# A weight chunk fetched in two halves around a pair of token rows, and eight sums of squares placed at other units

## The chip, the cores and the metric

The kernel runs on all 8 cores of one Trainium2 chip. Each core has its own engines: PE (matrix multiply, with its weight loads shown apart as PEld), DVE (vector), ACT (scalar), POOL, and SP, which here issues every DMA in one queue. The eight cores run the same program on eight slices of the sequence and exchange nothing. The metric is the device time of the slowest core, in microseconds.

## The reference, cut to what matters

One encoder layer over 512 positions of 2048 channels, in float32:

```python
h = rmsnorm(x, norm1_g)
u = h @ w_in                                   # 2048 -> 5120 columns
a_out = silu(layernorm(dwconv31(glu(u[..., :2048]))))
b_out = dilated_attention(u[..., 2048:])       # q, k, v; 8 heads, 3 patterns
x = x + concat([a_out, b_out]) @ w_out
h2 = rmsnorm(x, norm2_g)
x = x + (silu(g) * v) @ w_down                 # [g | v] = dwconv3(h2 @ w_up), 2 x 5632 columns
```

The change touches only how the first rmsnorm and the first columns of `u` are reached: the token rows, the first chunks of `w_in`, and the mean of x squared. Every core owns 64 output positions, but needs keys and values of all 512.

## The kernel before, in words

**Splitting.** Float32 operands are cut into a high and a low part, and a product is three matmuls: high x high, low x high, high x low. ACT writes the high part (`w_high`, line 502, a copy that rounds), DVE the low part (`w_low`, line 789, a subtraction). PE can use a weight only after both.

**Chunks and units.** The weights stream through in chunks of 128 x 2048 elements (1 MB) in the order that `chunk_plan` gives. A chunk is two units, u = 2c and 2c + 1, each a half of 128 x 1024. Five units of `w_high` and `w_low` are kept (`SPLITS = 5`), so `split_high(u)` waits until PE is done with unit u - 5. ACT and DVE run four units ahead of PE (`LEAD = 4`): in the pass for unit u of the big loop they split unit u + 4. The raw chunks lie in four slots at this stage, so chunk c + 4 is fetched when both halves of chunk c are split.

**The first units.** Chunks 0, 1, 4, 7 hold key columns and are multiplied with all 512 tokens: a unit is 24 matmuls into `acc`. Chunks 2, 3, 5, 6 hold value and gate columns of the convolution group for the core's own 96 tokens: a unit is 6 matmuls into `side`. So units 2, 3, 8, 9, 14, 15 are long ones, and 4 to 7 and 10 to 13 short ones. Units 2 and 3 come from chunk 1, units 8 and 9 from chunk 4, units 10 and 11 from chunk 5, units 14 and 15 from chunk 7.

**The tokens.** The token rows come in eight pairs of 128 x 512 tiles (0.5 MB each pair), the first four into `x_first`, the others into `x_raw`. For each, ACT writes `h_high` and DVE `h_low` (line 806). ACT squares each pair into `x_squares`, and DVE adds the pairs up (line 798, `add_squares`); PE turns the sum into the means at unit 16 (`X_STATS`). `h_low` lies over `x_raw` in memory, so DVE's `x_low` of a pair in `x_raw` also waits until ACT has squared that pair.

**The order around the change** is written out by hand, in tables that say in which unit's pass a step stands:

```python
X_SPLIT = (None, None, None, None, 3, 3, 8, 9)   # x_high / x_low of pair 4, 5, 6, 7
X_SQUARE = {2: (0, 1), 8: (2,), 9: (3,)}         # ACT: squares of the first four pairs
X_ADD, X_STATS = {8: (1, 4), 9: (5, 6), 12: (2,), 14: (7, 3)}, 16
```

Within a pass DVE does first the `x_low` of that unit, then `split_low(u + 4)`, then the sums of that unit. Each engine runs its instructions in program order, so what stands first holds up what stands behind.

SP fetches in the order parameters, pair 0, first half of chunk 0, pair 1, second half, pairs 2 and 3, chunks 1, 2, 3, pairs 4 and 5, chunk 4 (once chunk 0 is split), pairs 6 and 7, constants, parameters, chunk 5 (once chunk 1 is split), and so on.

Of the kernel before, what the change touches and what calls it, by code (L numbers as in the profile page):

```python
# [48 lines left out]
HALF = KC // 2 * NCOL  # L49
# [36 lines left out]
CHUNKS = down_end(GROUPS - 1)  # L86
# [97 lines left out]
def hybrid_encoder_layer(nc, x_t, x_rows, w_in, w_out, w_up, w_down, params, consts, out):  # L184
    plan, slots = chunk_plan(), slot_plan()
    with ExitStack() as ctx:
        def sem(name):
            return ctx.enter_context(nc.semaphore(name))
# [125 lines left out]
        def raw(c):  # L314
            return raw_slots[slots[c][0]]
# [27 lines left out]
        gain_in, params_in, const_in, res_in = sem("gain_in"), sem("params_in"), sem("const_in"), sem("res_in")  # L343
        x_in = [sem(f"x_in{k}") for k in range(DT // 2)]
        first_in = sem("first_in")
        last_in, tables_ready, zeros_ready = (sem(n) for n in ("last_in", "tables_ready", "zeros_ready"))
        w_arrived = [sem(f"w_arrived{k}") for k in range(SLOTS)]
        w_high_ready, w_low_ready, unit_done = sem("w_high_ready"), sem("w_low_ready"), sem("unit_done")
        x_squared, x_added, h_high_ready, h_low_ready = (sem(n) for n in (
# [40 lines left out]


        X_SPLIT = (None, None, None, None, 3, 3, 8, 9)
        X_SQUARE = {2: (0, 1), 8: (2,), 9: (3,)}
        SQUARED = (0, 1, 4, 5, 6, 2, 7, 3)
        X_ADD, X_STATS = {8: (1, 4), 9: (5, 6), 12: (2,), 14: (7, 3)}, 16
        ADDED = sum(X_ADD.values(), ())
        K_OUT = 17
        GLU_END = [unit_after("gate", j) for j in range(2)]
# [34 lines left out]
        def _(sp):  # L433
            def fetch(c):
                stage, _, kg, n = plan[c]
                slot, _, before = slots[c]
                w = {"out": w_out, "down": w_down, "up_gate": w_up, "up_value": w_up}.get(stage, w_in)
# [21 lines left out]
                if c == 0:  # L459
                    for half, arrived in enumerate((first_in, w_arrived[slot])):  # L460
                        cols = slice(HALF * half, HALF * (half + 1))
                        fetch_x(half)
                        sp.dma_start(raw(c)[:, cols], w[kg, n][:, cols]).then_inc(arrived, 16)
                elif c == CHUNKS - 1:

                    sp.dma_start(raw(c)[:, 0:HALF], w[kg, n][:, 0:HALF]).then_inc(last_in, 16)
                    sp.dma_start(raw(c)[:, HALF:], w[kg, n][:, HALF:]).then_inc(w_arrived[slot], 16)
                else:
                    sp.dma_start(raw(c)[:], w[kg, n]).then_inc(w_arrived[slot], 16)
# [5 lines left out]

            sp.dma_start(par[:, 0:P_G2], params[:, 0:P_G2]).then_inc(gain_in, 16)
            fetch(0)
            for pairs, chunks in (((2, 3), (1, 2, 3)), ((4, 5), (4,)), ((6, 7), ())):
                for pair in pairs:
                    fetch_x(pair)  # L480
                for c in chunks:
                    fetch(c)
# [15 lines left out]
        def _(act):  # L498
# [5 lines left out]
            def split_high(u):  # L504

                if u >= UNITS:
                    return
                c, half = u // 2, u % 2
                if u == UNITS - 2:
                    act.wait_ge(last_in, 16)  # L510
                elif half == 0 or c == CHUNKS - 1:
                    act.wait_ge(w_arrived[slots[c][0]], arrivals(c))
                if u >= SPLITS:

                    act.wait_ge(unit_done, u - SPLITS + 1)
                activate(w_high[:, u % SPLITS, :], raw(c)[:, HALF * half:HALF * (half + 1)], ACT.Copy
                         ).then_inc(w_high_ready, 1)
# [110 lines left out]
            for j in range(KC):  # L628
# [5 lines left out]
                    act.wait_ge(w_arrived[slots[0][0]] if j else first_in, 16)  # L634
                cols = slice(NCOL * (j % 2), NCOL * (j % 2 + 1))
                activate(w_high[:, j // 2, cols], raw(0)[:, NCOL * j:NCOL * (j + 1)], ACT.Copy).then_inc(w_high_ready, 1)
            x_high(2)
            x_high(3)
            for u in range(2, LEAD):
                split_high(u)  # L640

            for u in range(UNITS):
# [126 lines left out]
        def _(dve):  # L769
# [174 lines left out]
            for j in range(KC):  # L944
                if j % 2 == 0:
# [3 lines left out]
                dve.wait_ge(w_high_ready, j + 1)  # L949
                v.tensor_tensor(w_low[:, j // 2, cols], raw(0)[:, NCOL * j:NCOL * (j + 1)],  # L950
                                w_high[:, j // 2, cols].bitcast(F32), ALU.subtract).then_inc(w_low_ready, 1)
            for j in range(4, 8):
                x_low(j)
            for u in range(2, LEAD):
                split_low(u)

            for u in range(UNITS):
# [438 lines left out]
```

## Time and profile before

| What | us |
|---|---|
| runs: median (all three) | 711.89 (711.39, 711.89, 743.23) |
| profiled execution | 708.29 |
| span of its slowest core (core 7) | 706.5 |
| spans of the eight cores | 700.9 to 706.5 |
| PE busy / DVE busy / ACT busy on core 7 | 672.8 / 587.5 / 554.1 |

The span runs from the first to the last instruction of a core; the profiled execution's own time is 1.8 us more than the longest span. The profile follows the slowest core, core 7. A busy PE counts a matmul from issue to its modelled end (0.39 us), while the next is issued 0.23 us later, so "idle" in a row is counted from the modelled end.

### The profile page before, as it was taken

The page shows a single profiled execution, that of the slowest core. Times are in us where ns is not written, and L with a number is a line of the kernel's source. Part 1 is how long each engine was busy: PE and PEld are TensorE (multiplying, and loading weights), DVE is VectorE, ACT ScalarE, POOL GpSimd, SP SyncE. Part 2 cuts the span into 40 slices and gives each one's busy share as a digit, 9 for nine tenths or more (in the row PEclk, how much of TensorE's full clock was granted, in tenths as well). Part 3 has the DMA queues.
Part 4 walks back from the last instruction along what each step waited for, and adds up shares of the span by engine and source line. Part 5 has one row for each costly group of instructions (what it writes and reads, how often), then busy time and mean ns, then how long its engine had stood idle before and what let it go on. Part 6 is the DMA issues. An engine that isn't in the chain of part 4 may idle for free.

```text
span 706.5 us, 8470 instructions; the slowest of 8 cores (700.9 to 706.5 us)
## 1 busy us (share of the span) xinstructions
PE 672.8 (95%) x3008; PEld 453.8 (64%) x3008; DVE 587.5 (83%) x850; ACT 554.1 (78%) x878; POOL 0.2 (0%) x4
## 2 busy tenths in 40 slices
PE   9998999999999999999989999999999888889887
PEld 5776777777778887655556666566665545445543
DVE  3668679998977655689989999999998888888986
ACT  4863958888777555679999999999997878778874
POOL 0000000000000000000000000000000000000000
PEclk9999999999999999999999999999999999999999
DMA  8995675555744699999999999999999999999993
GB/s 231 323 325 186 221 247 187 173 186 182 228 138 169 210 329 321 312 332 335 346 348 335 341 332 346 342 338 336 341 344 343 339 334 340 342 339 330 346 337 110
DMA packets 29383, 203.91 MB, mean 289 GB/s; under 512 B 3419, under 2 KB 3419, under 8 KB 5467
## 3 DMA queue, kind: packets, MB, share of 16 engines
q1 hardware_dynamic: 29341, 203.37, 85.7%
q8 instruction: 24, 0.39, 0.2%
q14 instruction: 18, 0.15, 0.1%
HBM read 202.83 MB, written 0.52 MB: 288 GB/s over the span
## 4 chain that ended last, share of the span: by engine, by line
PE 45%; DMA 28%; DVE 17%; ACT 6%; issue 2%; SPq 1%; ACTq 0%; DVEq 0%
DMA w_raw<-w_up_dram 19%; DVE w_low L789 13%; PE acc L1096 9%; PE acc L1098 8%; PE acc L1097 8%; DMA w_raw<-w_in_dram 5%; DMA w_raw<-w_down_dram 5%; PE side L1096 4%; PE side L1098 4%; PE side L1097 4%; ACT w_high L502 4%; PE acc L1323 2%; DVE up_conv L935 1%; ACT up_conv L502 1%; ACT up_middle_tap L502 1%
## 5 line engine op out<-in xcount | busy, mean ns | idle before, releaser
L789 DVE TENSOR_TENSOR w_low<-w_raw,w_high 128x1024 fp32r<-128x1024 f32 x374 | 439.7, 1219 | 83.8 <-ACT w_high L502 81.5
L502 ACT ACTIVATE w_high<-w_raw 128x1024 fp32r<-128x1024 f32 (+1 forms) x378 | 383.8, 1056 | 91.7 <-PE acc L1098 37.8
L1096 PE MATMUL side<-w_high,h_high 128*66 128x512 f32 (+1 forms) x448 | 178.5, 398 | 10.2 <-DVE w_low L789 10.1
L1097 PE MATMUL side<-w_low,h_high 128*66 128x512 f32 (+1 forms) x448 | 176.2, 393 | 0.0
L1098 PE MATMUL side<-w_high,h_low 128*66 128x512 f32 (+1 forms) x448 | 175.9, 393 | 0.0
L1096 PEld LDWEIGHTS side<-w_high,h_high 128*66 128x66 f32 (+1 forms) x448 | 62.7, 140 | 59.7 <-DVE w_low L789 25.1
L1096 PE MATMUL acc<-w_high,h_high 128*128 128x512 f32 x240 | 95.0, 396 | 3.3 <-DVE w_low L789 3.3
L1098 PE MATMUL acc<-w_high,h_low 128*128 128x512 f32 x240 | 94.3, 393 | 0.0
L1097 PE MATMUL acc<-w_low,h_high 128*128 128x512 f32 x240 | 94.2, 393 | 0.0
L1098 PEld LDWEIGHTS side<-w_high,h_low 128*66 128x66 f32 (+1 forms) x448 | 62.7, 140 | 40.9
L1323 PE MATMUL acc<-w_high,hidden_parts 128*128 128x512 f32 x176 | 73.8, 420 | 12.3 <-DVE w_low L789 12.2
L1097 PEld LDWEIGHTS side<-w_low,h_high 128*66 128x66 f32 (+1 forms) x448 | 62.8, 140 | 35.4
L1323 PE MATMUL acc<-w_low,hidden_parts 128*128 128x512 f32 x176 | 69.2, 393 | 0.0
L1096 PEld LDWEIGHTS acc<-w_high,h_high 128*128 128x128 f32 x240 | 45.5, 190 | 14.1 <-DVE w_low L789 4.2
L1323 PEld LDWEIGHTS acc<-w_high,hidden_parts 128*128 128x128 f32 x176 | 33.1, 188 | 32.6 <-DVE w_low L789 25.0
L1098 PEld LDWEIGHTS acc<-w_high,h_low 128*128 128x128 f32 x240 | 45.4, 189 | 9.7
L1097 PEld LDWEIGHTS acc<-w_low,h_high 128*128 128x128 f32 x240 | 45.4, 189 | 9.3
L502 ACT ACTIVATE tap_products<-glu_t,channel_params 128x66 f32<-128x66 f32 x120 | 31.3, 339 | 11.1 <-DVE tap_product_sum L867 9.3
L1323 PEld LDWEIGHTS acc<-w_low,hidden_parts 128*128 128x128 f32 x176 | 33.1, 188 | 6.3 <-issue 0.5
L502 ACT ACTIVATE up_conv<-turn,channel_params 128x64 f32<-128x64 f32 x88 | 35.4, 403 | 0.0
L502 ACT ACTIVATE up_middle_tap<-turn,channel_params 128x64 f32<-128x64 f32 x88 | 28.0, 318 | 0.0
L854 DVE SCALAR_TENSOR_TENSOR conv<-glu_t,channel_params,conv 128x66 f32<-128x66 f32 x120 | 26.2, 279 | 0.0
(144 smaller groups left out, 506.6 us busy)
## 6 DMA issues: line engine op xcount, KB each, us to landing
w_raw<-w_up_dram SPq DMA_DIRECT2D x88, 1024.0 KB, 28.4
w_raw<-w_down_dram SPq DMA_DIRECT2D x43, 1024.0 KB, 31.8
w_raw<-w_in_dram SPq DMA_DIRECT2D x39, 1024.0 KB, 6.6
w_raw<-w_out_dram SPq DMA_DIRECT2D x16, 1024.0 KB, 11.3
x_first<-x_t_dram SPq DMA_DIRECT2D x4, 512.0 KB, 10.5
x_raw<-x_t_dram SPq DMA_DIRECT2D x4, 512.0 KB, 21.3
w_raw<-w_in_dram SPq DMA_DIRECT2D x2, 512.0 KB, 9.2
w_raw<-w_down_dram SPq DMA_DIRECT2D x2, 512.0 KB, 30.6
```

The costliest lines, as they stand in the source:

```text
L502: return nc.scalar.activation(*args, **kwargs)
L789: v.tensor_tensor(w_low[:, u % SPLITS, :], raw(u // 2)[:, HALF * half:HALF * (half + 1)], w_high[:, u % SPLITS, :].bitcast(F32), ALU.subtr ...
L854: ins = v.scalar_tensor_tensor(out=y, in0=src, scalar=w, in1=y, op0=ALU.mult, op1=ALU.add)
L935: v.scalar_tensor_tensor(out=y, in0=turn[:, part, QROWS * t + 2:QROWS * t + 2 + ROWS], scalar=param(P_FW + 3 * f + 2), in1=y, op0=ALU.mult ...
L1096: mm(bank, high(j), wh, start=first and j == 0, stop=False)
L1097: mm(bank, high(j), wl, start=False, stop=False)
L1098: done = mm(bank, low(j), wh, start=False, stop=last and j == KC // 2 - 1)
L1323: done = mm(acc[:, n, :], hid[:, i % 2, half + j, :], w[:, u % SPLITS, NCOL * j:NCOL * (j + 1)], start=i == 0 and half + j == 0 and w is w ...
```

## The change

The diff, whole:

```diff
--- before.py
+++ after.py
@@ -343,7 +343,7 @@
         gain_in, params_in, const_in, res_in = sem("gain_in"), sem("params_in"), sem("const_in"), sem("res_in")
         x_in = [sem(f"x_in{k}") for k in range(DT // 2)]
         first_in = sem("first_in")
-        last_in, tables_ready, zeros_ready = (sem(n) for n in ("last_in", "tables_ready", "zeros_ready"))
+        second_in, last_in, tables_ready, zeros_ready = (sem(n) for n in ("second_in", "last_in", "tables_ready", "zeros_ready"))
         w_arrived = [sem(f"w_arrived{k}") for k in range(SLOTS)]
         w_high_ready, w_low_ready, unit_done = sem("w_high_ready"), sem("w_low_ready"), sem("unit_done")
         x_squared, x_added, h_high_ready, h_low_ready = (sem(n) for n in (
@@ -390,9 +390,9 @@
 
 
         X_SPLIT = (None, None, None, None, 3, 3, 8, 9)
-        X_SQUARE = {2: (0, 1), 8: (2,), 9: (3,)}
-        SQUARED = (0, 1, 4, 5, 6, 2, 7, 3)
-        X_ADD, X_STATS = {8: (1, 4), 9: (5, 6), 12: (2,), 14: (7, 3)}, 16
+        X_SQUARE = {2: (0, 1), 10: (2,), 11: (3,)}
+        SQUARED = (0, 1, 4, 5, 6, 7, 2, 3)
+        X_ADD, X_STATS = {3: (1, 4, 5), 11: (6, 7), 12: (2,), 14: (3,)}, 16
         ADDED = sum(X_ADD.values(), ())
         K_OUT = 17
         GLU_END = [unit_after("gate", j) for j in range(2)]
@@ -461,6 +461,10 @@
                         cols = slice(HALF * half, HALF * (half + 1))
                         fetch_x(half)
                         sp.dma_start(raw(c)[:, cols], w[kg, n][:, cols]).then_inc(arrived, 16)
+                elif c == 1:
+                    sp.dma_start(raw(c)[:, 0:HALF], w[kg, n][:, 0:HALF]).then_inc(second_in, 16)
+                    fetch_x(3)
+                    sp.dma_start(raw(c)[:, HALF:], w[kg, n][:, HALF:]).then_inc(w_arrived[slot], 16)
                 elif c == CHUNKS - 1:
 
                     sp.dma_start(raw(c)[:, 0:HALF], w[kg, n][:, 0:HALF]).then_inc(last_in, 16)
@@ -475,7 +479,7 @@
 
             sp.dma_start(par[:, 0:P_G2], params[:, 0:P_G2]).then_inc(gain_in, 16)
             fetch(0)
-            for pairs, chunks in (((2, 3), (1, 2, 3)), ((4, 5), (4,)), ((6, 7), ())):
+            for pairs, chunks in (((2,), (1, 2, 3)), ((4, 5), (4,)), ((6, 7), ())):
                 for pair in pairs:
                     fetch_x(pair)
                 for c in chunks:
@@ -508,7 +512,9 @@
                 c, half = u // 2, u % 2
                 if u == UNITS - 2:
                     act.wait_ge(last_in, 16)
-                elif half == 0 or c == CHUNKS - 1:
+                elif u == 2:
+                    act.wait_ge(second_in, 16)
+                elif half == 0 or c in (1, CHUNKS - 1):
                     act.wait_ge(w_arrived[slots[c][0]], arrivals(c))
                 if u >= SPLITS:
 
@@ -634,9 +640,8 @@
                     act.wait_ge(w_arrived[slots[0][0]] if j else first_in, 16)
                 cols = slice(NCOL * (j % 2), NCOL * (j % 2 + 1))
                 activate(w_high[:, j // 2, cols], raw(0)[:, NCOL * j:NCOL * (j + 1)], ACT.Copy).then_inc(w_high_ready, 1)
-            x_high(2)
-            x_high(3)
             for u in range(2, LEAD):
+                x_high(u)
                 split_high(u)
 
             for u in range(UNITS):
@@ -949,9 +954,9 @@
                 dve.wait_ge(w_high_ready, j + 1)
                 v.tensor_tensor(w_low[:, j // 2, cols], raw(0)[:, NCOL * j:NCOL * (j + 1)],
                                 w_high[:, j // 2, cols].bitcast(F32), ALU.subtract).then_inc(w_low_ready, 1)
-            for j in range(4, 8):
-                x_low(j)
             for u in range(2, LEAD):
+                x_low(2 * u)
+                x_low(2 * u + 1)
                 split_low(u)
 
             for u in range(UNITS):
```

It has three parts.

1. **Chunk 1 in halves.** Its 1 MB load becomes two of 0.5 MB, the first ahead of token pair 3, the second behind it. ACT and DVE take the first half between pair 2 and pair 3.
2. **Squares.** ACT squares pairs 2 and 3 two passes later, at units 10 and 11, behind `split_high(14)` and `split_high(15)`.
3. **Sums.** DVE adds the pairs 1, 4 and 5 in the pass of unit 3, 6 and 7 in that of unit 11, 2 and 3 in those of 12 and 14. The number of sums is the same.

First place: SP's queue at the start (w_raw_68, 69, 70 are the slots of chunks 1, 2, 3, w_raw_67 that of chunks 0 and 4). Before:

```order
L474 DMA x_first<-x_t_dram 128x1024
L463 DMA w_raw_67<-w_in_dram 128x1024
L474 DMA x_first<-x_t_dram 128x1024 x2
L469 DMA w_raw_68<-w_in_dram 128x2048
L469 DMA w_raw_69<-w_in_dram 128x2048
L469 DMA w_raw_70<-w_in_dram 128x2048
L474 DMA x_raw<-x_t_dram 128x1024 x2
```

Now:

```order
L478 DMA x_first<-x_t_dram 128x1024
L463 DMA w_raw_67<-w_in_dram 128x1024
L478 DMA x_first<-x_t_dram 128x1024
L465 DMA w_raw_68<-w_in_dram 128x1024
L478 DMA x_first<-x_t_dram 128x1024
L467 DMA w_raw_68<-w_in_dram 128x1024
L473 DMA w_raw_69<-w_in_dram 128x2048
L473 DMA w_raw_70<-w_in_dram 128x2048
L478 DMA x_raw<-x_t_dram 128x1024 x2
```

The load of 128x2048 into w_raw_68 is now two of 128x1024, one on each side of the second of the two pairs; everything from w_raw_69 on has the same bytes ahead of it as it had.

Second place: DVE in the passes from unit 0 on, from `split_low(6)` (the first row on w_raw_70) to `split_low(12)`. Before:

```order
L789 TENSOR_TENSOR w_low<-w_raw_70,w_high 128x1024 [waits w_high_ready]
L806 SCALAR_TENSOR_TENSOR h_low<-x_raw,channel_params,h_high 128x512 [waits x_squared,h_high_ready] x4
L789 TENSOR_TENSOR w_low<-w_raw_70,w_high 128x1024 [waits w_high_ready]
L789 TENSOR_TENSOR w_low<-w_raw_67,w_high 128x1024 [waits w_high_ready] x2
L789 TENSOR_TENSOR w_low<-w_raw_68,w_high 128x1024 [waits w_high_ready] x2
L806 SCALAR_TENSOR_TENSOR h_low<-x_raw,channel_params,h_high 128x512 [waits x_squared,h_high_ready] x2
L789 TENSOR_TENSOR w_low<-w_raw_69,w_high 128x1024 [waits w_high_ready]
```

Now:

```order
L794 TENSOR_TENSOR w_low<-w_raw_70,w_high 128x1024 [waits w_high_ready]
L811 SCALAR_TENSOR_TENSOR h_low<-x_raw,channel_params,h_high 128x512 [waits x_squared,h_high_ready] x4
L794 TENSOR_TENSOR w_low<-w_raw_70,w_high 128x1024 [waits w_high_ready]
L803 TENSOR_TENSOR x_squares<-x_squares 128x1024 [waits x_squared]
L803 TENSOR_TENSOR x_squares<-x_squares 128x1024 [waits x_added,x_squared] x2
L794 TENSOR_TENSOR w_low<-w_raw_67,w_high 128x1024 [waits w_high_ready] x2
L794 TENSOR_TENSOR w_low<-w_raw_68,w_high 128x1024 [waits w_high_ready] x2
L811 SCALAR_TENSOR_TENSOR h_low<-x_raw,channel_params,h_high 128x512 [waits x_squared,h_high_ready] x2
L794 TENSOR_TENSOR w_low<-w_raw_69,w_high 128x1024 [waits w_high_ready]
```

Three sums of squares now stand between the second half of chunk 3 (`split_low(7)`) and the first of chunk 4 (w_raw_67, `split_low(8)`), where there was none.

Third place: DVE from `split_low(12)` (first row) to `split_low(16)`. Before:

```order
L789 TENSOR_TENSOR w_low<-w_raw_69,w_high 128x1024 [waits w_high_ready]
L798 TENSOR_TENSOR x_squares<-x_squares 128x1024 [waits x_squared]
L798 TENSOR_TENSOR x_squares<-x_squares 128x1024 [waits x_added,x_squared]
L806 SCALAR_TENSOR_TENSOR h_low<-x_raw,channel_params,h_high 128x512 [waits x_squared,h_high_ready] x2
L789 TENSOR_TENSOR w_low<-w_raw_69,w_high 128x1024 [waits w_high_ready]
L798 TENSOR_TENSOR x_squares<-x_squares 128x1024 [waits x_added,x_squared] x2
L789 TENSOR_TENSOR w_low<-w_raw_70,w_high 128x1024 [waits w_high_ready] x2
L789 TENSOR_TENSOR w_low<-w_raw_67,w_high 128x1024 [waits w_high_ready]
```

Now:

```order
L794 TENSOR_TENSOR w_low<-w_raw_69,w_high 128x1024 [waits w_high_ready]
L811 SCALAR_TENSOR_TENSOR h_low<-x_raw,channel_params,h_high 128x512 [waits x_squared,h_high_ready] x2
L794 TENSOR_TENSOR w_low<-w_raw_69,w_high 128x1024 [waits w_high_ready]
L794 TENSOR_TENSOR w_low<-w_raw_70,w_high 128x1024 [waits w_high_ready] x2
L803 TENSOR_TENSOR x_squares<-x_squares 128x1024 [waits x_added,x_squared] x2
L794 TENSOR_TENSOR w_low<-w_raw_67,w_high 128x1024 [waits w_high_ready]
```

Ahead of the first half of chunk 7 (w_raw_70, `split_low(14)`) there were four sums in two pairs; now there is none, and two stand behind its second half.

## Rows read from the trace of the kernel before

**Rows 1.** The page: busy us per engine; DMA busy in tenths over 40 slices.

```profile
PE 672.8 (95%) x3008; PEld 453.8 (64%) x3008; DVE 587.5 (83%) x850; ACT 554.1 (78%) x878; POOL 0.2 (0%) x4
...
DMA  8995675555744699999999999999999999999993
```

**Rows 2.** The cores: us from first to last instruction, mean granted clock.

```profile
core 1: 700.9 us, clock 0.998
...
core 3: 705.2 us, clock 0.998
...
core 7: 706.5 us, clock 0.998
```

**Rows 3.** Timeline of PE, core 7: start us, us, engine, line, operation, idle before.

```profile
21.24 0.39 PE L1280 MATMUL acc<-w_high,h_low 128*128 128x512 f32 x1
...
22.96 0.50 PE L1096 MATMUL acc<-w_high,h_high 128*128 128x512 f32 x1 [1.34 <-DVE w_low L789]
...
38.14 0.39 PE L1096 MATMUL side<-w_high,h_high 128*96 128x512 f32 x1
...
39.53 0.39 PE L1096 MATMUL acc<-w_high,h_high 128*128 128x512 f32 x1
...
58.39 0.51 PE L1096 MATMUL acc<-w_high,h_high 128*128 128x512 f32 x1 [1.97 <-DVE w_low L789]
```

**Rows 4.** The same of core 1, then of core 3: unit 14.

```profile
56.22 0.50 PE L1096 MATMUL acc<-w_high,h_high 128*128 128x512 f32 x1 [1.95 <-DVE w_low L789]
...
58.96 0.50 PE L1096 MATMUL acc<-w_high,h_high 128*128 128x512 f32 x1 [1.97 <-DVE w_low L789]
```

**Rows 5.** Stretches of core 7: length, busy us of PE to POOL, PEclk, DMA.

```profile
58.00:59.00 1.00, 0.61 (x2) 0.57 (x3) 1.00 (x2) 0.00 (x0) 0.00 (x0) 0.88 0.95 401
59.00:60.00 1.00, 1.00 (x4) 0.71 (x4) 1.00 (x2) 0.00 (x0) 0.00 (x0) 0.50 1.05 442
60.00:61.00 1.00, 1.00 (x4) 0.81 (x3) 1.00 (x2) 0.00 (x0) 0.00 (x0) 0.50 0.11 41
61.00:62.00 1.00, 1.00 (x4) 0.81 (x3) 1.00 (x2) 0.00 (x0) 0.00 (x0) 0.50 0.08 16
```

**Rows 6.** The same stretch of core 3, then of core 4.

```profile
55.00:60.00 5.00, 2.67 (x11) 1.76 (x12) 4.90 (x6) 3.42 (x4) 0.00 (x0) 1.00 0.59 210
...
55.00:60.00 5.00, 3.27 (x8) 2.59 (x9) 5.00 (x6) 1.21 (x2) 0.00 (x0) 0.70 0.62 228
```

**Rows 7.** Timeline of ACT, core 7.

```profile
16.09 2.62 ACT L502 ACTIVATE h_high<-x_first,channel_params 128x512 fp32r<-128x512 f32 x4 [1.07 <-DMA x_first<-x_t_dram]
...
20.59 2.00 ACT L502 ACTIVATE w_high<-w_raw 128x1024 fp32r<-128x1024 f32 x2 [1.89 <-DMA w_raw<-w_in_dram]
...
23.17 2.01 ACT L502 ACTIVATE w_high<-w_raw 128x1024 fp32r<-128x1024 f32 x2 [0.57 <-DMA w_raw<-w_in_dram]
...
31.23 1.32 ACT L502 ACTIVATE h_high<-x_raw,channel_params 128x512 fp32r<-128x512 f32 x2
...
42.98 2.01 ACT L502 ACTIVATE w_high<-w_raw 128x1024 fp32r<-128x1024 f32 x2 [6.34 <-DMA w_raw<-w_in_dram]
```

**Rows 8.** Timeline of DVE, core 7.

```profile
34.94 3.49 DVE L789 TENSOR_TENSOR w_low<-w_raw,w_high 128x1024 fp32r<-128x1024 f32 x3
...
44.08 2.36 DVE L789 TENSOR_TENSOR w_low<-w_raw,w_high 128x1024 fp32r<-128x1024 f32 x2 [5.65 <-ACT w_high L502]
...
49.73 2.54 DVE L798 TENSOR_TENSOR x_squares<-x_squares 128x1024 f32<-128x1024 f32 x2
...
57.12 3.49 DVE L789 TENSOR_TENSOR w_low<-w_raw,w_high 128x1024 fp32r<-128x1024 f32 x3
```

**Rows 9.** Timeline of DVE, core 3.

```profile
35.01 3.49 DVE L789 TENSOR_TENSOR w_low<-w_raw,w_high 128x1024 fp32r<-128x1024 f32 x3
```

**Rows 10.** Waits of PE, 66 to 300 us, then 300 to 707: us, times, longest.

```profile
PE side L1244 <- issue: 0.2, 1, 0.2
...
PE acc L1323 <- DVE w_low L789: 12.2, 17, 1.9
```

## Prediction

> **What bounds the kernel now.** I read the page first [rows 1]: PE is busy for 672.8 of 706.5 us, and the DMA engines are full for the first three slices of 17.7 us, partly idle until about 250 us, and full from there to the end. So the last two thirds run at the pace of the weight stream. What the start is worth then depends on whether time won there reaches the end. Two views answer that. The waits of PE show only 0.2 us between 66 and 300 us, so PE's matmuls set the pace in that stretch; behind it the longest sum is 12.2 us in 17 waits for the low parts of weights, spread out [rows 10]. And the cores can be compared: unit 14 starts at 56.22 us on core 1, at 58.96 on core 3 and at 58.39 on core 7 [rows 3, 4], which then loses 1.6 us to the clock (below), so counts as 60.0. Their spans are 700.9, 705.2 and 706.5 us [rows 2], that is 644.7, 646.2 and 646.5 us behind that point. A core that is 3.8 us later there ends 5.6 us later: delay at unit 14 reaches the end whole. So the change is judged by when unit 14 starts, and by the clock there.
>
> Up to unit 14, the timeline of PE on core 7 has two waits [rows 3]: 1.34 us ahead of unit 2 (22.96 us), 1.97 us ahead of unit 14 (58.39 us), both for DVE's low part. Between them PE runs without a stop. Behind the second wait the granted clock is 0.88, 0.50, 0.50, 0.50 over four slices of 1 us [rows 5], that is, PE went down from 2.4 to 1.2 GHz after the idle stretch; 0.12 + 3 x 0.50 = 1.6 us of work is lost. The wait of 1.97 us is on core 3 too, but there the clock stayed at 1.00, while it fell to 0.70 in the same stretch on core 4 [rows 6]. So whether the clock falls after such a wait differs from core to core.
>
> **The change, part by part.**
>
> *Chunk 1 in halves.* ACT takes tokens in one piece of 2.62 us from 16.09, then idles 1.89 us for chunk 1 and starts on it at 20.59 [rows 7]. Now the first half lands where pair 3 landed, at 17.4 us or a little before (ACT passed from pair 2 to pair 3 without a stop, 16.09 + 1.3). ACT's half takes 1.0, DVE's 1.2: `split_low(2)` is ready by 20 us. PE issued its last matmul of unit 1 at 21.24 and can go on at 21.24 + 0.23 = 21.47: unit 2 gains 22.96 - 21.47 = 1.5 us. The second half lands when the whole chunk did, since the same bytes stand ahead of it; `split_low(3)` is done by 23 us and is needed at 27. SP issues one load more; it is covered by the queue, whose next chunk is taken only at 23.17 [rows 7]. What would the extra load cost if it did cost something? The floor is 0: chunk 2 follows chunk 1 by 2.6 us for 1 MB, and pair 3 followed pair 2 within 1.3 us, so halves land at the pace of the stream. The upper bound is one half's whole time again, 1.3 us. I take 0, as the row of pair 2 and 3 is at this very place.
>
> The Trainium skill (DMA: Bandwidth & Descriptors, the section Anatomy of one DMA) speaks against the halves: each DMA carries a fixed cost of about 2.0 us, whatever its size. An estimate by that page puts everything behind the first half 2 us later; the sum by it would be about 713 us, by the rows it stays as below. The trace does not bear it out for queued loads, as pair 3 came 1.3 us behind pair 2.
>
> *Sums at unit 3.* This is the dear part. Now three sums stand between `split_low(7)` and `split_low(8)`. DVE starts three halves at 34.94 that take 3.49 in all [rows 8], a pitch of 1.13, so `split_low(7)` makes way at 36.07. Two sums take 2.54 [rows 8], three 3.8: `split_low(8)` runs from 39.9 to 41.1, and unit 8 starts at 41.15. PE would be there earlier: units 2 to 7 took 39.53 - 22.96 = 16.57 [rows 3], so from 21.47 PE reaches unit 8 at 38.0. It now waits 3.1 us, where before there was no wait; and the 1.5 us won at unit 2 is gone into that wait, so the halves are worth nothing at the end. Who else waits: `split_low(8)` and (9) also release the fetch of chunk 8, 3.8 us later, but the queue then still holds chunks 5 to 7 (chunk 5 lands only at 42.98 [rows 7]), so nothing is late for it. `split_low(10)` starts at 44.08 [rows 8] because of chunk 5's landing, after DVE is done with (9) at 42.2.
>
> *Sums off units 8 and 9.* Before, four sums stood ahead of `split_low(14)`: two of them begin at 49.73 and take 2.54, two more follow, and the split starts at 57.12 [rows 8]. Without these 5.0 us DVE would be ready by 52.1. ACT's part of unit 14 must wait until PE is done with unit 9. A short unit is 1.39 (38.14 to 39.53), a long one (16.57 - 4 x 1.39) / 2 = 5.5 [rows 3]. So that is 41.15 + 11.0 = 52.2; then 1.0 on ACT and 1.2 on DVE: ready at 54.5. PE reaches unit 14 at 41.15 + 2 x 5.5 + 4 x 1.39 = 57.7. No wait there any more.
>
> *Squares at units 10 and 11.* Same two instructions of 1.0 us, put behind the splits 14 and 15. This frees DVE's `x_low` of pair 7 by 1 us, which is no longer awaited. The last sums come 2 us before the means are wanted at unit 16 (57.7 + 11). Nothing.
>
> **Sum.** Unit 14 starts at 57.7 in place of 58.39: -0.7 us on core 7, if the clock falls once as before, at unit 8 in place of unit 14. The new wait of 3.1 us is longer than that of 1.97, so I take the fall for granted on most cores, and on the late ones. On core 3, DVE's row stands at 35.01 [rows 9], so unit 14 at 57.8 + 1.6 = 59.4 against 58.96 without a fall: +0.4. The slowest core goes from 706.5 (core 7) to 706.5 - 0.7 = 705.8 (core 7; core 3: 705.6). The profiled execution's 708.29 becomes 707.6. The timed runs stand higher, 711.89 in the median, 3.6 us above the profiled one; I put the difference on them: 711.9 - 0.7 = **711.2 us**, no change that can be seen (about 2%, or 14 us, is what can be told from no change here).
>
> **Rivals.**
> 1. *The clock holds through the wait at unit 8* (for it: on core 3 it held through 1.97 us; against: the wait is 1.1 us longer). Then core 7 keeps the 0.7 and the 1.6 as well: -2.3, core 3 gains 1.2; the slowest core is at about 704.2: **709.6**. Chance 0.2.
> 2. *Slower: the new wait throttles where the old one did not.* The place is unit 8, the price 1.6 us on a core that ran at full clock before. It decides when the slowest core of the runs before was one like core 3, and then gives +0.4; were the halves to cost their upper bound of 1.3 us as well, tokens of pair 5 (used by ACT at 31.23 [rows 7]) would come late by part of it and `split_low(7)` with them, +1.3 at most. **712.3**, up to 713.6. Chance 0.2.
> 3. *The sums hide under the short units and unit 8 doesn't wait.* Then unit 14 is at 38.0 + 16.6 = 54.6, ready just in time: -3.8, and no fall, -1.6: **706.5**. Against it stand the order on DVE and the 2.54 for two sums; PE has 1.9 us between 36.07 and 38.0 to cover 3.8 + 1.2. Chance 0.03.
> 4. *What is won is given back in the stretch with full DMA.* Then there is no difference: **711.9**. The three cores' spans speak against it. Chance 0.07.
>
> The forecast itself has 0.5. All cases lie between 706.5 and 713.6; the executions shown differ by 3.6 us (708.29 to 711.89), of which I allow one to two on either side. The range is 707.5 to 714.5. For faster by over 2% the time would have to be under 697.7, for slower over 726.1; no case comes near: 0.01 and 0.02.
>
> **What would show it.** In the timeline of PE on the profile after: no wait at unit 2, at about 21.5 us; a wait of about 3 us ahead of unit 8, ended by DVE's low part, at about 41.1; none at unit 14, at 57.7, or 59.3 where the clock fell. DVE: three sums in a row from 36.1. The granted clock at half between 41 and 46 us on most cores, and full from 56 to 62. Waits of PE behind 66 us as before. The prediction is wrong if unit 8 starts without a wait, if unit 14 waits again, or if the spans move otherwise than unit 14 does.

## Result and profile after

The changed kernel takes 713.16 us in the median of 20 runs, the kernel before 711.29 us in 20 runs on the same chip. The ratio is 1.0036, with an interval of 1.0026 to 1.0046: 2.6 us slower, less than the 14 us that would count as slower, but more than the measurement leaves open. The forecast was 711.2 us and no change. The profiled execution took 712.63 us (before 708.29 us); that difference is larger than the timed one, as the profile before shows a fast execution, under the lowest of the 20 timed runs (709.96 us). On one of the chips used below, most executions ran with a die at a lower clock; the four kernels measured there have no ratio, and only spans of cores at full clock are compared.

The spans of the kernel after, to be read against [rows 2] (us from first to last instruction, mean granted clock):

```profile
core 1: 710.5 us, clock 0.993
...
core 3: 707.6 us, clock 0.993
core 4: 710.8 us, clock 0.990
...
core 7: 708.9 us, clock 0.990
```

Every core is longer, and none has the mean clock of 0.998 any more. The mean over the eight cores is 708.7 us, before 703.6.

PE's timeline on core 7 of the kernel after, as in [rows 3] (start us, us, engine, line, operation, idle before):

```profile
21.99 0.39 PE L1101 MATMUL acc<-w_high,h_high 128*128 128x512 f32 x1
...
38.47 0.47 PE L1101 MATMUL side<-w_high,h_high 128*96 128x512 f32 x1 [1.29 <-DVE w_low L794]
...
43.40 0.50 PE L1101 MATMUL acc<-w_high,h_high 128*128 128x512 f32 x1 [3.30 <-DVE w_low L794]
...
61.57 0.39 PE L1101 MATMUL acc<-w_high,h_high 128*128 128x512 f32 x1
```

Unit 2 starts at 21.99 without a wait (22.96 before), and unit 14 at 61.57 without one. There are two new waits: 3.30 us ahead of unit 8, which was forecast, and 1.29 us ahead of unit 7, which was not. On the eight cores the first is 3.29 to 3.31 us, the second 0.29 to 2.24 us. Unit 8 begins at 43.40, and not at 41.15.

DVE on the same core, as in [rows 8], shows why unit 8 waits:

```profile
35.87 1.42 DVE L811 SCALAR_TENSOR_TENSOR h_low<-x_raw,channel_params,h_high 128x512 fp32r<-128x512 f32 x2 [0.76 <-ACT x_squares L506]
37.20 1.22 DVE L794 TENSOR_TENSOR w_low<-w_raw,w_high 128x1024 fp32r<-128x1024 f32 x1
38.34 3.88 DVE L803 TENSOR_TENSOR x_squares<-x_squares 128x1024 f32<-128x1024 f32 x3
42.13 2.35 DVE L794 TENSOR_TENSOR w_low<-w_raw,w_high 128x1024 fp32r<-128x1024 f32 x2
```

`split_low(7)` starts at 37.20, where it was first of the three at 34.94 in [rows 8]. The three sums behind it take 3.88 us, and `split_low(8)` starts at 42.13. The order is the one that was foreseen; all of it stands 2.3 us later.

ACT on core 7 of the kernel after, as in [rows 7], shows where these 2.3 us come from (each row is a start and a length in us, as before):

```profile
16.32 1.34 ACT L506 ACTIVATE h_high<-x_first,channel_params 128x512 fp32r<-128x512 f32 x2 [2.27 <-DMA x_first<-x_t_dram]
18.17 1.06 ACT L506 ACTIVATE w_high<-w_raw 128x1024 fp32r<-128x1024 f32 x1 [0.50 <-DMA w_raw<-w_in_dram]
19.84 1.34 ACT L506 ACTIVATE h_high<-x_first,channel_params 128x512 fp32r<-128x512 f32 x2 [0.61 <-DMA x_first<-x_t_dram]
22.29 1.06 ACT L506 ACTIVATE w_high<-w_raw 128x1024 fp32r<-128x1024 f32 x1 [1.11 <-DMA w_raw<-w_in_dram]
25.32 2.01 ACT L506 ACTIVATE w_high<-w_raw 128x1024 fp32r<-128x1024 f32 x2 [1.97 <-DMA w_raw<-w_in_dram]
...
33.49 1.32 ACT L506 ACTIVATE h_high<-x_raw,channel_params 128x512 fp32r<-128x512 f32 x2
```

ACT waits for each load of the first five rows, so its starts tell when they landed. The second half of chunk 1 comes at 22.29; the whole chunk came at 20.59. Chunk 2 comes at 25.32 instead of 23.17. Pair 5 is taken at 33.49 (31.23 before), and `split_low(7)` stands behind DVE's part of it. From pair 2's start to chunk 2's start it is 9.0 us here, and 7.08 in [rows 7]. Over the eight cores the mean is 9.3 us after and 6.9 before. How much this interval, "pair 2 to chunk 2" below (mean over the eight cores), grows is the price of the halves in the queue.

Loads as slow as these halves stand in the kernel before, too, ahead of the stretch that [rows 7] show. ACT on core 7 there takes pair 1, then the second half of chunk 0:

```profile
10.46 1.34 ACT L502 ACTIVATE h_high<-x_first,channel_params 128x512 fp32r<-128x512 f32 x2 [0.47 <-DMA x_first<-x_t_dram]
13.86 1.15 ACT L502 ACTIVATE w_high<-w_raw 128x512 fp32r<-128x512 f32 x2 [2.06 <-DMA w_raw<-w_in_dram]
```

That half is 128 half rows of 4 KB, like those of chunk 1, and lands 3.40 us behind pair 1; pair 2 lands 2.23 us behind it (16.09, [rows 7]). Both are 0.5 MB. Over the eight cores the means are 2.8 and 2.7 us, where pair 3 follows pair 2 by 1.3 us.

The queue's rate says the same. Stretches of core 7, the kernel before, then the kernel after (length, busy us of PE to POOL, PEclk, DMA share, GB/s):

```profile
10.00:12.00 2.00, 2.00 (x9) 1.37 (x8) 1.58 (x4) 1.34 (x2) 0.00 (x0) 1.00 1.08 252
12.00:14.00 2.00, 2.00 (x11) 1.65 (x10) 0.64 (x1) 0.14 (x1) 0.00 (x0) 1.00 1.00 240
14.00:16.00 2.00, 2.00 (x10) 1.68 (x9) 1.29 (x2) 1.02 (x2) 0.00 (x0) 1.00 0.97 307
16.00:18.00 2.00, 2.00 (x10) 1.66 (x9) 1.16 (x2) 1.91 (x4) 0.00 (x0) 1.00 1.05 373
```

```profile
14.00:16.00 2.00, 2.00 (x10) 1.65 (x10) 0.86 (x2) 0.06 (x1) 0.00 (x0) 1.00 1.02 186
16.00:18.00 2.00, 2.00 (x11) 1.65 (x10) 0.92 (x2) 1.34 (x2) 0.00 (x0) 1.00 0.89 266
```

From 14 us on, the DMA engines are nearly as full after (1.02, 0.89) as before (0.97, 1.05), but move 186 and 266 GB/s instead of 307 and 373: the packets take longer in the mean, the queue is not empty. Before, the rate is low (252 and 240) while the second half of chunk 0 comes in.

The clock on core 7 of the kernel after, as in [rows 5]:

```profile
44.00:45.00 1.00, 1.00 (x6) 0.82 (x5) 0.48 (x1) 0.00 (x0) 0.00 (x0) 0.98 0.89 344
45.00:46.00 1.00, 1.00 (x4) 0.81 (x3) 0.00 (x0) 0.00 (x0) 0.00 (x0) 0.50 0.76 279
46.00:47.00 1.00, 1.00 (x4) 0.71 (x4) 0.00 (x0) 0.45 (x1) 0.00 (x0) 0.50 0.90 320
47.00:48.00 1.00, 1.00 (x4) 0.81 (x3) 0.36 (x1) 1.00 (x2) 0.00 (x0) 0.50 0.98 393
48.00:49.00 1.00, 1.00 (x5) 0.78 (x4) 1.00 (x2) 1.00 (x2) 0.00 (x0) 0.82 1.10 393
```

The granted clock falls to half, from 2.4 to 1.2 GHz, behind the wait at unit 8, which costs 0.02 + 3 x 0.50 + 0.18 = 1.7 us. It does so on all eight cores, and at unit 14 on none.

### The profile page after: what moved, and what is told of

Read it like the earlier page. It is cut to its first block, busy times and chain, and to the rows that moved or that the text cites. A ratio compares the mean times of both kernels' runs of the same rounds, so it can differ in the third digit from the quotient of the medians.

```text
span 710.8 us, 8471 instructions; the slowest of 8 cores (705.3 to 710.8 us)
## 1 busy us (share of the span) xinstructions
PE 675.3 (95%) x3008; PEld 457.6 (64%) x3008; DVE 588.2 (83%) x850; ACT 554.5 (78%) x878; POOL 0.2 (0%) x4
## 4 chain that ended last, share of the span: by engine, by line
PE 49%; DMA 22%; DVE 17%; ACT 8%; issue 3%; SPq 1%; ACTq 0%; DVEq 0%
DMA w_raw<-w_up_dram 14%; DVE w_low L794 14%; PE acc L1101 9%; PE acc L1102 9%; PE acc L1103 9%; PE side L1101 5%; PE side L1103 5%; PE side L1102 5%; DMA w_raw<-w_down_dram 5%; ACT w_high L506 4%; DMA w_raw<-w_in_dram 3%; PE acc L1328 2%; ACT up_conv L506 2%; DVE up_conv L940 1%; ACT up_middle_tap L506 1%
```

## The experiments

**First question: which part costs?** The sums alone, and the halves alone.

*before_again*, the kernel before, unchanged.

> The kernel before, unchanged, profiled once more. Its first profile gave spans of 700.9 to 706.5 us and `split_low(6)` at 22 to 24 us; all eight cores of the changed kernel stood 1.5 to 4.0 us later at that split. Theory 'the halves delay the loads': this profile shows the early split where the first did, within 1 us. Theory 'executions differ': it stands 2 us or more later on several cores, and the spans are near 708. The ratio should be 1.000 within 0.002 either way.

Ratio 1.0001 [0.9990, 1.0013]. The split that starts at 22 to 24 us in the first profile is `split_low(4)`, the first on chunk 2; `split_low(6)` starts at 25.7 to 27.3 us. Here `split_low(4)` starts at 22.1 to 24.0 us on the eight cores, and in the kernel after at 24.7 to 26.8. So the executions of the kernel before agree, and the halves delay the loads.

*sums_only*, the kernel before with the change's tables (they list seven sums, and not the eight of the title):

```diff
-        X_SQUARE = {2: (0, 1), 8: (2,), 9: (3,)}
-        X_ADD, X_STATS = {8: (1, 4), 9: (5, 6), 12: (2,), 14: (7, 3)}, 16
+        X_SQUARE = {2: (0, 1), 10: (2,), 11: (3,)}
+        X_ADD, X_STATS = {3: (1, 4, 5), 11: (6, 7), 12: (2,), 14: (3,)}, 16
```

> The kernel before with the new places of squares and sums alone, chunk 1 whole. Theory 'the halves delay the loads': loads land as before, no wait at unit 7, unit 8 waits 1.6 us and starts at 41.1 us on core 7 (like the prediction without its first part), unit 14 at 57.7; time 0 to 1 us under before. Theory 'the sums at unit 3 make it slower by themselves': unit 8 waits 1.6 us, the clock falls, 1 to 2 us over before.

Ratio 0.9996 [0.9985, 1.0007]. No core waits at unit 14; all wait at unit 8, for 1.28 to 3.04 us. PE's timeline there, core 3, then core 7, and in a third fence the clock of core 3, then of core 7, behind it:

```profile
39.71 0.55 PE L1096 MATMUL acc<-w_high,h_high 128*128 128x512 f32 x1 [2.21 <-DVE w_low L789]
```

```profile
40.23 0.50 PE L1096 MATMUL acc<-w_high,h_high 128*128 128x512 f32 x1 [3.03 <-DVE w_low L789]
```

```profile
40.00:42.00 2.00, 2.00 (x6) 1.56 (x6) 0.80 (x2) 1.11 (x2) 0.00 (x0) 0.51 0.99 336
...
40.00:42.00 2.00, 1.77 (x8) 1.47 (x9) 1.31 (x2) 1.04 (x2) 0.00 (x0) 1.00 0.97 324
42.00:44.00 2.00, 2.00 (x10) 1.65 (x9) 1.95 (x2) 2.00 (x4) 0.00 (x0) 1.00 0.95 307
```

Core 7 starts unit 8 at 40.23 after 3.03 us, where 41.1 and 1.6 us were expected: in this execution unit 2 began at 20.50 us there, and not at 22.96, so PE came sooner. Its clock holds, that of core 3 falls after only 2.21 us. It fell on five cores of eight. So the sums move the wait from unit 14 to unit 8, and the time stays: -0.3 us, between 1.1 less and 0.5 more.

*halves_only*, the kernel after with the old tables.

> The changed kernel with the old places of squares and sums. Theory 'the halves delay the loads': chunk 2 and everything behind it lands 2 to 3 us later, chunk 5 too, so unit 14 still waits for DVE and starts 2 to 3 us later than before: about 2 us over before. Theory 'a half costs nothing': unit 2 starts at 21.5 us, unit 14 at 58.4 as before; same time as before.

Ratio 1.0030 [1.0017, 1.0043], 2.1 us (1.2 to 3.0); pair 2 to chunk 2 is 9.4 us. Within the noise the whole loss is in the halves. PE's timeline on core 5 has a wait at unit 7 here too, and the old ones at units 13 and 14 are still there (in the kernel before, this core waits 1.33 us at unit 13 and 1.97 us at unit 14):

```profile
39.36 0.74 PE L1101 MATMUL side<-w_high,h_high 128*96 128x512 f32 x1 [2.67 <-DVE w_low L794]
58.34 0.47 PE L1101 MATMUL side<-w_high,h_high 128*96 128x512 f32 x1 [0.70 <-DVE w_low L794]
61.93 0.50 PE L1101 MATMUL acc<-w_high,h_high 128*128 128x512 f32 x1 [1.96 <-DVE w_low L794]
```

*part_halves*, the change with chunk 1 cut by partitions, 64 and 64, in rows of 8 KB:

```diff
-                    sp.dma_start(raw(c)[:, 0:HALF], w[kg, n][:, 0:HALF]).then_inc(second_in, 16)
+                    sp.dma_start(raw(c)[0:P // 2, :], w[kg, n][0:P // 2, :]).then_inc(second_in, 16)
...
-                    sp.dma_start(raw(c)[:, HALF:], w[kg, n][:, HALF:]).then_inc(w_arrived[slot], 16)
+                    sp.dma_start(raw(c)[P // 2:, :], w[kg, n][P // 2:, :]).then_inc(w_arrived[slot], 16)
```

> The changed kernel, but chunk 1's two loads are cut by partitions (64 partitions x 8 KB each) and not by columns (128 partitions x 4 KB); the splits of chunk 1 wait for both. Same number of loads, same order in the queue. Theory 'shorter rows move slower': chunk 2 lands where it does in the kernel before (ACT takes it at 21 to 23 us), `split_low(6)` at 22 to 24 us; time 1 to 2 us under the changed kernel. Theory 'every load has a fixed cost of about 2 us': chunk 2 lands as late as in the changed kernel (25 us), same time as that. Theory 'pair 3 between the halves is the cause' says the same as the fixed cost.

Ratio 1.0060 [1.0043, 1.0078]. Slower than either expectation. These halves have long rows, but they brought a cost of their own: from 14 to 22 us, while these loads ran, packets of 8 KB took 580 to 1000 ns in the median (by core and stretch of 2 us), and 309 ns in the median behind 60 us. It decides nothing about rows.

**Second question: the length of a row, the number of loads, or the order?** All on the kernel before.

*back_to_back*, chunk 1 in two halves, both behind pair 3, at their old place:

```diff
+                elif c == 1:
+                    sp.dma_start(raw(c)[:, 0:HALF], w[kg, n][:, 0:HALF]).then_inc(second_in, 16)
+                    sp.dma_start(raw(c)[:, HALF:], w[kg, n][:, HALF:]).then_inc(w_arrived[slot], 16)
```

> The kernel before, but chunk 1 comes as two column halves of 0.5 MB one right behind the other, after pair 3; all sums and all compute in the old places. Theory 'a load of 0.5 MB is dear by itself': chunk 2 lands 2 us later than before, as it did with the halves around the pair; about 2 us (0.3%) over before. Theory 'pair 3 between the halves is dear': chunk 2 lands as before; same time as before.

*one_load_4k*, chunk 1 in one load of 1 MB with rows of 4 KB, from a tensor `w_second` of its own that holds the two halves one after the other:

```diff
+                    sp.dma_start(raw(c)[:].rearrange("p (h n) -> p h n", h=2),
+                                 w_second.rearrange("h p n -> p h n")).then_inc(w_arrived[slot], 16)
```

> The kernel before, but chunk 1 is read from its own tensor of two halves of 128 x 1024, in one load of 1 MB with rows of 4 KB (in place of 8 KB). Theory 'rows of 4 KB are slow': the DMA engines move 160 to 250 GB/s until 16 us in place of 300 to 380, chunk 2 lands 2 us later, 0.3% over before. Theory 'the number of loads counts': chunk 2 lands as before, same time as before.

*merged_23*, pairs 2 and 3 in one load of 1 MB.

> The kernel before, but token pairs 2 and 3 come in one load of 1 MB (rows of 8 KB) in place of two of 0.5 MB (rows of 4 KB). Both theories of rows and of loads: chunk 1 and all behind it land 1 to 2 us earlier, unit 14 too, time 1 to 2 us under before. Theory 'halves only cost where a weight chunk is cut': no difference.

*sums5*, three sums in the pass of unit 5:

```diff
-        X_ADD, X_STATS = {8: (1, 4), 9: (5, 6), 12: (2,), 14: (7, 3)}, 16
+        X_ADD, X_STATS = {5: (1, 4, 5), 11: (6, 7), 12: (2,), 14: (3,)}, 16
```

> The kernel before with squares and sums as in the change, but the three sums of pairs 1, 4, 5 in the pass of unit 5, behind `split_low(9)`, where DVE waits for chunk 5. My account (sums at unit 3 make unit 8 wait, and that wait throttles PE): no wait at unit 8 (39.5 us), none at unit 14 (56 us instead of 58.4), no fall of the clock on any core by 62 us; 2.0 to 3.5 us under before. Theory 'the sums' places are of no account, as later waits set the end': same time as before.

The mean spans of cores at full clock (each uncertain by some 0.3 us) are 704.5 us for the kernel before, 705.0 for *back_to_back*, 704.4 for *one_load_4k*, 704.0 for *merged_23*, 701.2 for *sums5*. So rows of 4 KB in one load cost nothing that can be seen, and one load fewer gains little; *sums5* gains most.

*back_to_back_again* and *sums5_again*, the same two on another chip, *halves_sums5*, the kernel after with the table of *sums5*, and *merged_all_sums5*, with three loads fewer.

> Before, with chunk 1 in two column halves, one right behind the other, both behind pair 3. If each load more costs its own fixed time, the loss is that of the change's halves, some 2 us: ratio 1.0025 to 1.0035. If it is the taking of turns between weight halves and token pairs that costs, 0 to 0.6 us: 1.000 to 1.001.

> Before, with three sums in unit 5's pass, where DVE idles 5.65 us for chunk 5, in place of unit 3's. If unit 14's wait costs what the timeline shows (1.97 us plus what the clock loses there), the time falls by 2.5 to 4 us: ratio 0.9945 to 0.9965. If the wait was only moved, as with the sums in unit 3's pass: 0.999 to 1.001.

> The change's halves, with three sums in unit 5's pass. If the halves delay everything behind them and the delay is carried to the end whole, this is 2.3 us above the kernel with whole chunk and the same sums, that is about 1 us below before: 0.9985. If the loss of the halves needs the wait at unit 8 or 14 to come through, it is level with the whole chunk: 0.9955.

> Before, with three sums in unit 5's pass and with token pairs 2 and 3, 4 and 5, 6 and 7 each in one load of 1 MB: three loads fewer. If each load has a price in the queue, it is 0.5 to 1.5 us below the kernel with the sums alone: ratio 0.993 to 0.995. If loads in a queue cost nothing, or the first pair of two now comes later by what the fewer loads save: level with it, 0.9945 to 0.9965.

| Kernel | Ratio to before | Pair 2 to chunk 2, us |
|---|---|---|
| back_to_back_again | 1.0014 [1.0001, 1.0027] | 7.0 |
| sums5_again | 0.9948 [0.9930, 0.9966] | 7.0 |
| halves_sums5 | 0.9988 [0.9974, 1.0002] | 9.5 |
| merged_all_sums5 | 0.9955 [0.9938, 0.9972] | 6.3, from the landing of both pairs |

(*before_again* has 6.7, so some 0.3 us mean nothing.) The halves cost 0.4%, 2.8 us (1.2 to 4.4), with these sums too, and need no wait at unit 8 or 14 to come through. PE's timeline of *halves_sums5* on core 0 shows the waits that they make, at units 7 and 13; *sums5_again* has none over 0.2 us between 23 and 66 us on any core:

```profile
38.50 0.47 PE L1101 MATMUL side<-w_high,h_high 128*96 128x512 f32 x1 [2.43 <-DVE w_low L794]
...
56.19 0.47 PE L1101 MATMUL side<-w_high,h_high 128*96 128x512 f32 x1 [0.99 <-DVE w_low L794]
```

A load more at the old place, behind pair 3, costs 1.0 us (0.1 to 1.9), between the two expectations, and chunk 2 isn't late for it. Loads fewer gain nothing: the 6.3 us of *merged_all_sums5* begin when both pairs have landed, and from there *sums5_again* takes 7.0 - 1.3 = 5.7 us; chunk 2 lands at 22.0 us in the mean, against 22.3. The order or the reading had to hold the rest.

**Third question: taking turns, or reading half rows?** With the sums of the kernel before.

*order_only*, the change's order of loads with chunk 1 whole between pairs 2 and 3, and the change's order of splits:

```diff
-                    sp.dma_start(raw(c)[:, 0:HALF], w[kg, n][:, 0:HALF]).then_inc(second_in, 16)
-                    fetch_x(3)
-                    sp.dma_start(raw(c)[:, HALF:], w[kg, n][:, HALF:]).then_inc(w_arrived[slot], 16)
+                    sp.dma_start(raw(c)[:], w[kg, n]).then_inc(w_arrived[slot], 16)
+                    fetch_x(3)
```

> The change's order of loads without its halves: pair 2, chunk 1 in its one load of 1 MB, pair 3; splits of tokens and weights in the change's order, sums where they were before. As many loads as before. If taking turns between tokens and weights slows the queue, split_low(6) is late by 1 us or more and the ratio is 1.0015 to 1.003. If it is the halves themselves: 0.999 to 1.001, split_low(6) where it was.

*halves_ahead*, both halves between pairs 2 and 3 (`fetch_x(3)` behind the second).

> The change's halves, one right behind the other between pair 2 and pair 3; sums where they were before. If taking turns costs and the extra load costs 1 us, as it did back to back behind pair 3: 1.0 to 1.5 us, ratio 1.0015 to 1.002. If any halves ahead of pair 3 cost what the change's do: 1.003.

*halves_own*, the change's loads, but from `w_second`, where each half is one piece of 512 KB:

```diff
-                    sp.dma_start(raw(c)[:, 0:HALF], w[kg, n][:, 0:HALF]).then_inc(second_in, 16)
+                    sp.dma_start(raw(c)[:, 0:HALF], w_second[0]).then_inc(second_in, 16)
...
-                    sp.dma_start(raw(c)[:, HALF:], w[kg, n][:, HALF:]).then_inc(w_arrived[slot], 16)
+                    sp.dma_start(raw(c)[:, HALF:], w_second[1]).then_inc(w_arrived[slot], 16)
```

> The change's halves around pair 3, read from a tensor in which each half lies in one piece of 512 KB, in place of half rows of 4 KB that stand 8 KB apart; sums where they were before. If reading half rows is what is slow, the loss is gone: 0.999 to 1.001. If it is the number or the order of loads: 1.003 as before, split_low(6) about 2.5 us late.

*halves_of_2*, chunk 2 in two halves one behind the other.

> Before, with chunk 2 in place of chunk 1 in two column halves, one right behind the other. If a load more has a price of 1 us wherever it stands: ratio 1.0014, split_low(6) 1 us late. If the price is that of the first loads alone, or of the order: 0.9995 to 1.0005.

| Kernel | Ratio to before | Pair 2 to chunk 2, us |
|---|---|---|
| order_only | 1.0000 [0.9988, 1.0012] | 7.2 |
| halves_ahead | 1.0030 [1.0017, 1.0044] | 8.5 |
| halves_own | 1.0011 [1.0000, 1.0022] | 7.3 |
| halves_of_2 | 1.0005 [0.9994, 1.0016] | other chunk cut |

Taking turns costs nothing that can be measured (0.9 us either way). *halves_ahead* costs what the change's halves do, with no pair between them. *halves_of_2* is unclear: its interval holds both expectations. There the first half of chunk 2 lands 2.9 us behind chunk 1 in the mean, about as late as the whole chunk in the kernel before (3.0). The same halves as in the change, in the same order and number, but read from one piece each, land almost as fast as the whole chunk. ACT's timeline on core 7 of *halves_own*, against that of the kernel after above:

```profile
16.11 1.34 ACT L506 ACTIVATE h_high<-x_first,channel_params 128x512 fp32r<-128x512 f32 x2 [2.21 <-DMA x_first<-x_t_dram]
17.65 1.06 ACT L506 ACTIVATE w_high<-w_raw 128x1024 fp32r<-128x1024 f32 x1 [0.21 <-DMA w_raw<-w_second_dram]
18.92 1.34 ACT L506 ACTIVATE h_high<-x_first,channel_params 128x512 fp32r<-128x512 f32 x2 [0.21 <-DMA x_first<-x_t_dram]
20.19 1.06 ACT L506 ACTIVATE w_high<-w_raw 128x1024 fp32r<-128x1024 f32 x1
```

Here ACT goes from one piece to the next with next to no idle time; the second half is there 1.27 us behind pair 3 or earlier, and in the kernel after 2.45 us behind it. So of the 2.1 us that the halves cost, about 1.3 (0.1 to 2.5) are the reading of half rows of 4 KB that stand 8 KB apart; 0.8 (0 to 1.6) is left. *one_load_4k* fits: its rows are as short, but it reads all that lies between them. `w_second` is also another tensor, at another place in memory. That place alone is not faster: *one_load_4k* reads 1 MB from it in 2.65 us in the mean, as the kernel before does from `w_in` (2.62). Half rows from `w_second` were not run.

*sums5_beside* and *halves_own_sums5* were run together, to see whether unit 2's earlier start is worth anything when no wait stands behind it.

> As sums5_again, on the chip of the run beside it: 0.993 to 0.9966.

> The change's halves read from a tensor of their own, each in one piece, with three sums in unit 5's pass. If the halves then still cost what they did with the old sums (1.0011), it is 0.4 to 1.1 us above the kernel with those sums and the whole chunk: 0.9955 to 0.9975. If the 1.5 us that the first half wins at unit 2 reach the end once neither unit 8 nor unit 14 waits, it is 0.5 to 1.0 us below it: 0.993 to 0.9945.

Ratios 0.9944 [0.9931, 0.9957] and 0.9942 [0.9930, 0.9955]: level, where *halves_sums5* lost 2.8 us against *sums5_again*. With these sums all of the loss that can be measured is in the way the halves are read. Read from one piece they still bring nothing that can be measured: in *sums5_again* PE waits over 0.2 us for unit 2 on three cores only, 0.4 us in the mean over the eight, so there is little to win.

## Why the prediction was wrong

**The step that failed** is "What would the extra load cost if it did cost something?", with its answer 0 and its upper bound of 1.3 us. It measured 2.1 us with the old sums (1.0030) and 2.8 us with those of unit 5 (0.9988 against 0.9948), more than the bound (the interval of the first reaches down to 1.2 us). The working took a half for a load like pair 3, since both are 0.5 MB in rows of 4 KB, and [rows 7] show pair 3 within 1.3 us of pair 2. But the half is read differently, and pair 3 is the fastest of the small loads. No row of the forecast held half a chunk, though the trace did: the second half of chunk 0 lands 2.8 us behind pair 1 in the mean. With 2.8 us for each half of chunk 1 and 1.3 for pair 3, an estimate from these rows, the end of chunk 1 would lie 6.9 us behind pair 2, and not 3.9: 3.0 us late. It lay 6.3 us behind it in the kernel after, 2.4 us late, and `split_low(7)` 2.3 us on core 7. With the measured term the sum of the forecast is 711.2 + 2.1 to 2.8 = 713.3 to 714.0 us; 713.16 were measured. That fit is in part luck, as the forecast stood on a median of 711.89 for the kernel before, and 711.29 were measured beside the kernel after: as a difference the sum gives -0.7 + 2.1 to 2.8 = 1.4 to 2.1 us, and 2.6 (1.8 to 3.3) were measured. The second rival had the mechanism (pair 5's tokens late, `split_low(7)` with them) and a price up to 713.6.

**The other steps.**
- Unit 2 gains and it is worth nothing: right. It starts without a wait on all cores but core 1 (0.48 us). But the 1.5 us were read from core 7, which had the longest wait there; the mean over the eight cores before was 0.5 us.
- Three sums at unit 3: right. 3.88 us for them (3.8 forecast), 3.30 us of waiting at unit 8 (3.1).
- No wait at unit 14: right, though at 61.57 us and not at 59.3, by the delay above.
- The clock falls at unit 8 on most cores: right, on all eight.
- The sum of the moved sums, -0.7 us on core 7 and +0.4 on core 3: right in size, as far as *sums_only* can tell (0.9996).
- A delay at unit 14 reaches the end whole: right. Add to unit 14's start the time lost to the clock right behind it and take the mean over the eight cores: the rest of the span is 645.5 us for the kernel before, and 643.9 to 647.7 us for the 13 other kernels in which it was read, while the part up to unit 14 moves by more than 7 us. The rest alone differs by up to 3.8 us, so this holds for the large moves and not for a single microsecond. Over 156 cores of the 20 traces (all but four that ran much longer), one that is 1 us later there ends 0.93 us later.

The kernel after has the largest rest, 647.7 us. On cores 1, 4 and 7 its clock falls once more in the stretch from 228 to 236 us. Core 4, the slowest, there (length, busy us, PEclk, DMA share, GB/s):

```profile
228.00:232.00 4.00, 4.00 (x34) 3.75 (x33) 3.69 (x6) 1.84 (x4) 0.00 (x0) 1.00 0.00 0
232.00:236.00 4.00, 4.00 (x13) 3.13 (x13) 3.83 (x8) 0.93 (x4) 0.00 (x0) 0.57 0.51 137
```

These rows have PE busy all the time ahead of it, so no wait that they show explains this fall; 0.43 x 4 = 1.7 us are lost on core 4. The kernel before has none there, but it is no mark of the halves: *sums_only* has it on three cores, at 228 to 231 us, and *sums5_again*, the faster kernel, on five, at 225 to 226. Over eight cores three falls make 0.6 us of the 2.2 us that the rest is longer than before. Why they come, and what the other 1.6 us are, is open; two executions of the kernel before already differ by 0.8 us there (645.5 and 646.3).

The forecast named one estimate by the Trainium skill (DMA: Bandwidth & Descriptors, Anatomy of one DMA), 2.0 us for each DMA and about 713 us in all. That section gives the 2.0 us for DMAs that GpSimd issues; here SP issues them all. The time agrees, but by luck, as the cause does not: *halves_own* has the same number of loads and loses 0.8 us, *back_to_back_again* has one load more and loses 1.0 us, and *order_only* shows no price for the place in the queue.

Open is also why a small load is slow only in some places. Pair 2 to chunk 2 is 9.3 us with a pair of token rows between the halves, 8.5 us for *halves_ahead*, and 7.0 us when both halves stand behind pair 3. The second half takes 1.3 us in the mean where it stands right behind the first, and 2.2 us where pair 3 stands between them. The token rows are 4 KB pieces out of 32 KB, and with them it is alike: in the kernel before pair 3 takes 1.3 us behind pair 2 and pair 5 takes 1.5 behind pair 4, but pairs 2 and 4, each behind a load of weights, 2.7 us. The same page of the Trainium skill (Latency and other measured facts) lists DMA copies that were slower at large powers of two between rows, 207 GB/s at 512 KiB and 164 at 2 MiB; here the distance is 8 KB, or 32 KB for the token rows, and no run here had such a large one.

## The version that beats both

*sums5_beside* takes 704.25 us in the median, 0.9944 of the kernel before, and *sums5_again* 0.9948. It changes the tables alone, as *sums5* shows them. DVE and PE on core 3 of *sums5_again*, in two fences:

```profile
34.63 3.49 DVE L789 TENSOR_TENSOR w_low<-w_raw,w_high 128x1024 fp32r<-128x1024 f32 x3
38.03 3.88 DVE L798 TENSOR_TENSOR x_squares<-x_squares 128x1024 f32<-128x1024 f32 x3
43.92 2.36 DVE L789 TENSOR_TENSOR w_low<-w_raw,w_high 128x1024 fp32r<-128x1024 f32 x2 [2.01 <-ACT w_high L502]
```

```profile
54.31 0.40 PE L1096 MATMUL acc<-w_high,h_high 128*128 128x512 f32 x1
```

The sums stand where DVE waited 5.65 us for chunk 5 [rows 8], behind `split_low(9)`; 2.01 us of that idle time are even left. Unit 14 starts 4.65 us earlier than in [rows 4], and the clock holds there on all cores. The change has its three sums two passes earlier, ahead of `split_low(8)`, and that is why unit 8 waits for them.

## What to carry to other kernels

Put work that nobody waits for into an idle stretch of its engine that the trace shows, and see that the stretch begins behind the last instruction that another engine is about to need. Before a load is cut, ask what a piece reads: a piece that takes half of every row isn't always half the load; here it took 2.2 to 2.7 us in the mean, where the whole of chunk 1 took 2.6. And give the price of a load a bound from its own kind: look through the whole trace for one that is read the same way, and take the slowest of them, not the nearest. Here the loads of chunk 0, a few rows earlier, had it.

## What the runs showed of the hardware

- Half of a 1 MB chunk, 128 half rows of 4 KB at a distance of 8 KB, is there 2.45 us behind the load ahead of it on core 7; from one piece of 512 KB it is there within 1.27 us.
- A load of 0.5 MB takes 1.3 us behind one load and 2.8 us behind another: in the kernel before, pair 3 behind pair 2, and the second half of chunk 0 behind pair 1 (means over eight cores). The rate of the queue is 240 to 252 GB/s around the second and 373 around the first.
- In *part_halves*, while two loads to 64 of the 128 partitions each ran, packets of 8 KB took 580 to 1000 ns in the median, against 309 behind 60 us.
- How long a wait is doesn't tell by itself whether the clock falls: it held after 3.03 us on one core of *sums_only* and fell after 2.21 us on another.
